# Gathering expert tokens with the operands' roles exchanged: token rows stationary, the one-hot moving

### What does this kernel compute?

```python
SEQ, D_MODEL, N_EXPERTS, TOP_K, D_EXPERT, DEPTH = 256, 1024, 16, 2, 512, 2

def reference(x, ...):
    for l in range(DEPTH):
        ...
        x = layer_norm(DN_ALPHA * x + merged @ w_out[l], ln1_g[l], ln1_b[l])
        y = grouped_moe(x, router_w, router_bias, exp_w_gate[l], exp_w_up[l], exp_w_down[l])
        x = layer_norm(DN_ALPHA * x + y, ln2_g[l], ln2_b[l])

def grouped_moe(x, router_w, router_bias, w_gate, w_up, w_down):
    ...                          # comb (token x expert): two weights per token
    for e in range(N_EXPERTS):
        h = jax.nn.silu(xt @ w_gate[e]) * (xt @ w_up[e])
        y = y + comb[:, e:e + 1] * (h @ w_down[e])
```

### Which lines change?

The gather is turned round: a 128x128 block of the token rows is the stationary operand, the one-hot of two pairs (256 slots) moves, and the result has a feature per partition, which is what the gate and up matmuls read. For two pairs that is 32 matmuls of 256 columns, where there were 16 of 512 and 16 transposes. The transposes and ScalarE's copy between are gone; the results go from PSUM to `xgT` in four copies for two pairs. `xt_hi` and `xt_lo` are written in block order, so ScalarE and VectorE read `x_tok` with a stride of four elements. VectorE makes one-hots for four experts at a time. For the first two pairs, the half that token tile 0 gives is computed early, and gate matmuls wait for each of the four results by itself; `residual(1, 0)` moves behind the first up matmuls. The order of scatter and slot matmuls, and the banks, are changed with it.

```diff
-FIXED = [("rp1", 2), ("rq", 3), ("XGA0", 0), ("XGB0", 1), ("XTA0", 0), ("XTB0", 1), ("SC0", 1)] + [(f"Y{i}", 4 + i) for i in range(4)]
+FIXED = [("XB00", 0), ("XB01", 1), ("XA00", 2), ("XA01", 3), ("rp1", 6), ("rq", 7), ("SC0", 0)] + [(f"Y{i}", 4 + i) for i in range(4)]
 for _i in range(PAIRS):
-    _a, _b, _c, _d = ((2, 3, 0, 1), (0, 1, 3, 2))[_i % 2]
+    _a, _b = ((2, 3), (0, 1))[_i % 2]
     FIXED += [(f"G{_i}", _a), (f"U{_i}", _b)]
     if _i + 1 < PAIRS:
-        FIXED += [(f"SC{_i + 1}", _a), (f"XGA{_i + 1}", _c), (f"XGB{_i + 1}", _d)]
-    FIXED += [(f"HT{_i}", _a)]
-    if _i + 1 < PAIRS:
-        FIXED += [(f"XTA{_i + 1}", _c), (f"XTB{_i + 1}", _d)]
-    FIXED += [(f"DA{_i}", _b), (f"DB{_i}", _a)]
+        FIXED += [(f"SC{_i + 1}", 0)]
+    if _i % 2 and _i + 1 < PAIRS:
+        FIXED += [(f"XA{_i // 2 + 1}{_j}", 2 + _j) for _j in range(2)]
+    FIXED += [(f"HT{_i}", 1)]
+    if _i % 2 and _i + 1 < PAIRS:
+        FIXED += [(f"XB{_i // 2 + 1}{_j}", 2 + _j) for _j in range(2)]
+    FIXED += [(f"DA{_i}", _a), (f"DB{_i}", _b)]
...
-        xg = o_mla[:, :, :].rearrange("p a b -> p (a b)")
-        xgT = mv[:, :, :].rearrange("p a (b c) -> p (a b) c", c=P)
+        xgT = [o_mla, mv[:, :, :].rearrange("p t (a c) -> p (t a) c", c=T)]
         hs, hh = [zs[:, 2 * i:2 * i + 2, :].rearrange("p a b -> p (a b)") for i in range(2)]
         hT_pair = pt[:, :, :].rearrange("p a b -> p (a b)")[:, 0:512]
         scat = onehot[:, 0:512].rearrange("p (q c) -> p q c", q=2)
-        G = onehot[:, 512:768].rearrange("p (t c) -> p t c", t=TT)
+        G = onehot[:, 512:1024].rearrange("p (t c) -> p t c", t=TT)
...
-                def gather_tile(o, t, half):
-
-                    c = slice(512 * half, 512 * half + 512)
-                    pe.matmul(o[:, :], G[:, t, :], xt_hi[:, t, c], start=t == 0, stop=False, skip_group_check=True)
-                    return pe.matmul(o[:, :], G[:, t, :], xt_lo[:, t, c], start=False, stop=t == TT - 1, skip_group_check=True)
-
-                def gather(names):
-
-                    for half, (o, done) in enumerate(names):
-                        for t in range(TT):
-                            mm = gather_tile(o, t, half)
-                        mm.then_inc(done, 1)
+                def gather_block(o, j, b, t, start, stop):
+
+                    for part, xs in enumerate((xt_hi, xt_lo)):
+                        mm = pe.matmul(o[:, j * T:(j + 1) * T], xs[:, t, b * P:(b + 1) * P], G[:, t, :],
+                                       start=start and part == 0, stop=stop and part == 1, skip_group_check=True)
+                    return mm
+
+                def gather(q, half):
+
+                    for i in range(2):
+                        name = f"X{'AB'[half]}{q}{i}"
+                        o = claim(pe, name)
+                        for j in range(2):
+                            for t in range(TT):
+                                mm = gather_block(o, j, 4 * half + 2 * i + j, t, t == 0, t == TT - 1)
+                        mm.then_inc(full(name), 1)
...
-                first = [claim(pe, f"XG{c}0") for c in "AB"]
-                for half in range(2):
-                    gather_tile(first[half], 0, half)
+                for name, b in (("XB00", 4), ("XB01", 6), ("XA01", 2), ("XA00", 0)):
+                    o = claim(pe, name)
+                    for j in range(2):
+                        gather_block(o, j, b + j, 0, j == 0, False)
...
-                def turn_gathered(o, half):
-                    for c in range(4):
-                        mm = turn(o[:, c * P:(c + 1) * P], xg[:, 512 * half + c * P:512 * half + (c + 1) * P])
-                    return mm
...
-                for half, c in enumerate("AB"):
+                for half in range(2):
                     pe.wait_ge(ev["xt_lo_made"], since("xt_lo_made") + (2 + half))
-                    gather_tile(first[half], 1, half).then_inc(full(f"XG{c}0"), 1)
-                for half, c in enumerate("AB"):
-                    landed(pe, f"XG{c}0")
-                    turn_gathered(claim(pe, f"XT{c}0"), half).then_inc(full(f"XT{c}0"), 1)
-                residual(1, 0)
+                    for i in range(2):
+                        name = f"X{'AB'[half]}0{i}"
+                        for j in range(2):
+                            mm = gather_block(view(name), j, 4 * half + 2 * i + j, 1, False, j == 1)
+                        mm.then_inc(full(name), 1)
...
+                            if part == 0 and i % 2 == 0 and k % 2 == 0:
+                                landed(pe, f"X{'AB'[k // 4]}{i // 2}{k % 4 // 2}")
                             for odd in range(2):
+                                c = P * (i % 2) + CAP * odd
                                 if k == 0:
                                     w = [weights_e(part, DK, F), None] if odd == 0 else [w[0], weights_e(part + 1, DK, F)]
-                                mm = pe.matmul(o[CAP * odd:CAP * odd + CAP, :], xgT[:, k, CAP * odd:CAP * odd + CAP], w[odd][:, k, :],
+                                mm = pe.matmul(o[CAP * odd:CAP * odd + CAP, :], xgT[k // 4][:, k % 4, c:c + CAP], w[odd][:, k, :],
...
-                    for c in "AB":
-                        landed(pe, f"XT{c}{i}")
+                    more = i + 1 < PAIRS
                     both(claim(pe, f"G{i}"), 0, 6 * i - 2).then_inc(full(f"G{i}"), 1)
                     if i == 0:
-                        pe.wait_ge(ev["g_made"], since("g_made") + 1)
-                        slots(claim(pe, "SC0")).then_inc(full("SC0"), 1)
+                        slots(0)
                     both(claim(pe, f"U{i}"), 2, 6 * i).then_inc(full(f"U{i}"), 1)
-                    if i:
-                        scatter(i - 1)
-                    if i + 1 < PAIRS:
-                        pe.wait_ge(ev["g_made"], since("g_made") + (i + 2))
-                        slots(claim(pe, f"SC{i + 1}")).then_inc(full(f"SC{i + 1}"), 1)
-                        gather([(claim(pe, f"XG{c}{i + 1}"), full(f"XG{c}{i + 1}")) for c in "AB"])
+                    if i == 0:
+                        residual(1, 0)
+                    elif i % 2 and more:
+                        scatter(i - 1, 0, 1)
+                        slots(i + 1)
+                        gather(i // 2 + 1, 0)
+                    else:
+                        scatter(i - 1, 0)
...
-                    if i + 1 < PAIRS:
-                        for half, c in enumerate("AB"):
-                            landed(pe, f"XG{c}{i + 1}")
-                            turn_gathered(claim(pe, f"XT{c}{i + 1}"), half).then_inc(full(f"XT{c}{i + 1}"), 1)
-
-                    if i == PAIRS - 1:
+                    if i % 2 and more:
+                        gather(i // 2 + 1, 1)
+                    elif i:
+                        scatter(i - 1, 1)
+                    if not more:
                         residual(1, 1)
+                    elif i % 2 == 0:
...
-                    act.activation(xt_hi[:, t, c], x_tok[:, t, c], ACT.Copy).then_inc(ev["xt_hi_made"], 1)
+                    act.activation(blocks(xt_hi[:, t, c]), by_block(x_tok[:, t, c]), ACT.Copy).then_inc(ev["xt_hi_made"], 1)
...
-                def turn_order(i):
-
-                    for half, c in enumerate("AB"):
-                        o = arrived(act, f"XG{c}{i}")
-                        act.activation(xg[:, 512 * half:512 * half + 512].rearrange("q (k p) -> q k p", k=4),
-                                       o[:, :].rearrange("q (p k) -> q k p", k=4), ACT.Copy).then_inc(free(f"XG{c}{i}"), 1)
-
-                turn_order(0)
+                def gathered_block(q, half, i):
+
+                    name = f"X{'AB'[half]}{q}{i}"
+                    o = arrived(act, name)
+                    act.activation(xgT[half][:, 2 * i:2 * i + 2, :], halves(o[:, :]), ACT.Copy).then_inc(free(name), 1)
+
+                gathered_block(0, 0, 0)
+                gathered_block(0, 0, 1)
+                gathered_block(0, 1, 1)
...
-                    dve.tensor_tensor(xt_lo[:, t, c], x_tok[:, t, c], xt_hi[:, t, c].bitcast(F32), ALU.subtract)\
+                    dve.tensor_tensor(blocks(xt_lo[:, t, c]), by_block(x_tok[:, t, c]), blocks(xt_hi[:, t, c].bitcast(F32)), ALU.subtract)\
...
-                    return dve.tensor_tensor(G[:, t, :].rearrange("p (o c) -> p o c", o=2),
-                                             cst[:, C_SLOT:C_SLOT + CAP].unsqueeze(1).broadcast_to([P, 2, CAP]),
-                                             slot[:, t, e:e + 2].unsqueeze(2).broadcast_to([P, 2, CAP]), ALU.is_equal)
+                    return dve.tensor_tensor(G[:, t, :].rearrange("p (o c) -> p o c", o=4),
+                                             cst[:, C_SLOT:C_SLOT + CAP].unsqueeze(1).broadcast_to([P, 4, CAP]),
+                                             slot[:, t, e:e + 4].unsqueeze(2).broadcast_to([P, 4, CAP]), ALU.is_equal)
```

(64 more changed lines are left out.)

### Where does the old version spend its time?

The page is one execution under the profiler, slowest core; times in us unless marked ns, Lnnn a source line. Parts: engine busy times, 40 slices in busy tenths (PEclk is TensorE's granted clock), DMA queues, the critical chain, the costliest instruction groups (busy, mean ns, idle before and its releaser), DMA issues.

```text
span 1135.1 us, 18395 instructions
## 1 busy us (share of the span) xinstructions
PE 1088.0 (96%) x7746; PEld 763.2 (67%) x7746; DVE 514.0 (45%) x1043; ACT 408.9 (36%) x765; POOL 20.8 (2%) x20
## 2 busy tenths in 40 slices
PE   7999999999999999999899999999999899999996
PEld 6998898988854444444389979888896544444442
DVE  5675765467662111111267667654584711111113
ACT  5457564546212111111244566544471211111112
POOL 0001000000000000000000010000010000000000
PEclk9999999999998999999989999999999999999998
DMA  8641622325597999999926325422257979999993
GB/s 283 225 152 44 223 76 77 144 79 178 193 387 299 425 427 426 425 428 427 414 80 220 134 62 183 143 79 76 75 187 288 387 301 428 426 429 427 426 427 161
DMA packets 63416, 291.55 MB, mean 257 GB/s; under 512 B 3773, under 2 KB 7141, under 8 KB 42341
## 3 DMA queue, kind: packets, MB, share of 16 engines
q1 hardware_dynamic: 62240, 286.01, 63.4%
q10 hardware_dynamic: 1093, 4.34, 1.0%
HBM read 289.29 MB, written 1.05 MB: 256 GB/s over the span
## 4 chain that ended last, share of the span: by engine, by line
PE 91%; DVE 3%; issue 2%; ACT 2%; DMA 1%; POOL 1%; POOLq 0%; SPq 0%; ACTq 0%; DVEq 0%
PE bank L1084 20%; PE bank L642 10%; PE bank L653 10%; PE bank L1124 10%; PE bank L657 10%; PE bank L953 5%; PE bank L600 5%; PE bank L775 3%; PE bank L594 2%; PE bank L1003 2%; PE bank L1058 1%; PE bank L803 1%; PE bank L1004 1%; PE bank L1059 1%; PE bank L802 1%
## 5 line engine op out<-in xcount | busy, mean ns | idle before, releaser
L657 PE MATMUL bank<-xh,W_lo 128*128 128x256 f32 x1008 | 147.2, 286 | 0.0
L657 PEld LDWEIGHTS bank<-xh,W_lo 128*128 128x128 f32 x1008 | 133.4, 194 | 0.1
L1084 PE MATMUL bank<-gdn_body,mv 128*64 128x512 f32 x384 | 126.2, 593 | 0.0
L1644 DVE TENSOR_TENSOR W_lo<-W,w_hi 128x1024 fp32r<-128x1024 f32 (+1 forms) x96 | 93.8, 991 | 10.4 <-ACT w_hi L1235 9.3
L1644 DVE TENSOR_TENSOR W_lo<-W,hi_front 128x1024 fp32r<-128x1024 f32 x62 | 74.2, 1223 | 53.0 <-ACT hi_front L1235 51.8
L1084 PE MATMUL bank<-W,mv 128*64 128x512 f32 x288 | 97.8, 592 | 0.0
L2087 DVE SCALAR_TENSOR_TENSOR zs<-bank,slot_w,zs 128x512 f32<-128x512 f32 x16 | 12.0, 751 | 183.9 <-PE bank L1084 183.9
L642 PE MATMUL bank<-xh,w_hi 128*128 128x256 f32 x576 | 90.0, 292 | 3.4 <-ACT w_hi L1235 3.4
L1235 ACT ACTIVATE w_hi<-W 128x1024 fp32r<-128x1024 f32 (+1 forms) x96 | 79.6, 838 | 22.1 <-PE bank L653 20.2
L653 PE MATMUL bank<-xl,w_hi 128*128 128x256 f32 x576 | 85.4, 284 | 1.5 <-POOL xl L2179 1.5
L1084 PEld LDWEIGHTS bank<-gdn_body,mv 128*64 128x64 f32 x384 | 39.5, 137 | 63.4 <-issue 62.1
(11 more groups left out here) (315 smaller groups left out, 1718.6 us busy)
## 6 DMA issues: line engine op xcount, KB each, us to landing
W<-in_w_in SPq DMA_DIRECT2D x22, 2048.0 KB, 8.6
gdn_body<-in_w_gate SPq DMA_DIRECT2D x12, 2048.0 KB, 15.0
gdn_body<-in_w_up SPq DMA_DIRECT2D x12, 2048.0 KB, 18.3
W<-in_w_down SPq DMA_DIRECT2D x12, 2048.0 KB, 21.9
gdn_body<-in_w_down SPq DMA_DIRECT2D x12, 2048.0 KB, 20.6
W<-in_w_gate SPq DMA_DIRECT2D x10, 2048.0 KB, 18.5
W<-in_w_up SPq DMA_DIRECT2D x8, 2048.0 KB, 18.1
W<-in_w_branch SPq DMA_DIRECT2D x6, 2048.0 KB, 8.5
```

What stands on the lines that cost most here:

```text
L657: mm = pe.matmul(o, lo[:, k, :], a_hi[:, k, :], start=False, stop=k == w_rows(j) - 1)
L1084: mm = pe.matmul(o[CAP * odd:CAP * odd + CAP, :], xgT[:, k, CAP * odd:CAP * odd + CAP], w[odd][:, k, :], start=k == 0, stop=k == DK - 1)
L1644: dve.tensor_tensor(lo_half(i), piece_of_w(i), hi_half(i).bitcast(F32), ALU.subtract).then_inc(ev["lo_made"], 1)
```

### What were the times without the change?

| what | before |
|---|---|
| time, median of 3 runs | 1137.16 us (1136.54 to 1137.88) |
| the profiled execution: its own time / its span | 1136.91 us / 1135.1 us |
| TensorE matmul busy | 1088.0 us, 96% |
| VectorE, ScalarE busy | 514.0 us, 408.9 us |
| DMA, 360 to 390 us, the first layer's experts | 0.99 busy, 416 GB/s |
| DMA, 390 to 550 us | 1.01 to 1.02 busy, 427 to 435 GB/s |
| DMA, 345 to 360 us, the head of that stage | 0.51 busy, 202 GB/s |
| DMA, 1110 to 1120 us, the end of the last pair | 0.53 busy, 211 GB/s |
| first refill of a freed weight buffer issued, first layer | at 358.67 us |
| first down matmul of two neighbouring pairs, second one | at 449.19 us (gate matmuls of that pair at 429.29 us) |
| the same kind of load for the same buffer issued, three pairs apart | at 430.34 and 510.78 us |
| within that pair: gather, 8 matmuls of 512 columns | 445.73 to 447.69 us |
| within that pair: 8 transposes of the gathered rows | from 448.13, 1.14 us |
| granted clock, 330 to 345 / 345 to 360 us | 0.94 / 0.83 |
| fp32r matmuls of 256 columns elsewhere (1008 in a row) | 147.2 us |

### Faster or slower?

The kernel needs nearly the same time, 0.37% more.

| | before | after |
|---|---|---|
| time, median of 10 runs each | 1136.86 us (1135.83 to 1137.88) | 1140.73 us (1140.06 to 1143.65) |
| ratio to before, 95% interval | | 1.0037 [1.0028, 1.0046] |
| span of the profiled execution | 1135.1 us | 1138.9 us |

The account below looks back on a forecast made before the run. The weight stream was taken to limit the expert stage by the last pair, so the head counts most: per layer 1.9 - 0.2 + 0.5 = 2.2 us, two layers 4.4 us, giving 1132.8 us, range 1129.0 to 1136.3 us.

Parts of the forecast that it names:

- the sum of the head: Work before the first refill: dropped copies and transposes and a moved residual matmul gain 1.9 us a layer, less 0.2 us.
- wider one-hots: VectorE's wider one-hots in the head cost about 0.2 us of the refill's gain.
- the stream of expert weights is the limit by the last pair: Expert stage: a pair's loads take about 29.5 us, TensorE 26.8 us, so the last pair's matmuls come late for weights.
- savings of the later pairs come back as waiting: Expert stage: later pairs' savings buy about 0.5 us per layer at most; the rest turns into waiting for weights.
- What a later pair saves: Later pairs of the expert stage: 1.1 us of transposes saved each, less 0.4 us for the gather in smaller pieces.
- the second half of the head's gather: In the head, before the first gate matmuls: it grows from about 1 to about 1.7 us.
- a part of the first gate matmuls would run at the low clock: Head: gate matmuls start near 347 instead of 349.94 us, partly at low clock, so the refill gains 1.9, not 2.9 us.
- The way to slower that I named: Last up and down matmuls: weight waits lower TensorE's clock, 2 to 4 us more per layer, about 1140 us; slower 0.09.

### Why was the prediction wrong?

The main cause of the loss is the order in which the token rows are now prepared. To give the exchanged gather contiguous stationary blocks, ScalarE and VectorE read the rows with a stride of four elements, and these conversions stand on the path through the router to the first gate matmul. They grew from 1.06 to 2.05 us (ScalarE) and from 1.23 to 2.00 us (VectorE) in the first token tile, and from 0.63 to 1.12 and from 0.69 to 1.07 us for each half of the second; by the rows 3.0 us a layer of it is on the path. Put alone into the kernel before, they cost 6.3 us (1143.23 us); with plain reads in the changed kernel and all else kept, so that only the order of the gathered features no longer fits the weights, it took 1136.19 us, 4.5 us less. Without them the change would win 1.8 us in one layer and 1.2 us in the other between the first conversion and the first reload of a freed weight buffer (the first refill), which is less.

Point by point:

- The step that failed was the sum of the head, the work ahead of the first refill: 1.9 us gained a layer, less 0.2 us for wider one-hots. It left out the conversions altogether, although the diff shows their new access patterns and the trace of before shows VectorE waiting 1.12 us for ScalarE's conversion and TensorE 0.94 us for VectorE's last one. The terms it had were right in the first layer and too large in the second. With the conversions put back to plain reads, the stretch from first conversion to first refill was 1.77 and 1.16 us shorter than in the old kernel, against the 1.7 us predicted; the missing term was +3.11 and +2.95 us, and the outcome +1.34 and +1.79 us.
- The step that the stream of expert weights is the limit by the last pair, and that savings of the later pairs come back as waiting, was right. The time from first refill to last down matmuls was 196.02 and 195.85 us before and 195.74 and 195.57 us after, 0.28 us gained a layer (0.5 predicted), although TensorE alone got through it much faster: with half the down weights left out of the stream, the changed kernel needed 187.77 and 187.43 us for the same stretch and 1125.89 us in all, the old one 195.06 us in both layers and 1135.02 us.
- What a later pair saves was undersized: 0.7 us predicted, (2 x 26.81 - 27.82 - 23.82) / 2 = 0.99 us measured. I had taken 0.146 us for a gather matmul of 256 columns from another stage of the kernel; they followed each other by 0.12 us. For the same reason the second half of the head's gather took 1.22 us (348.14 to 349.36 us) and not 1.7. The saving of the later pairs had no effect on the time, as the stream swallows it.
- That a part of the first gate matmuls would run at the low clock was right: those of the first layer took 8.58 us instead of 7.02 us.
- The way to slower that I named, 1140 us by a clock that falls behind the waits for weights, has the measured number and not the cause. In the profiled execution of the changed kernel the clock stayed at 1.00 behind waits of 1.25 and 2.63 us. With plain conversions in the changed kernel it did fall once behind a wait of 2.65 us, and the up matmuls there took 1.7 us longer, so the mechanism exists, but not as the reason for these 3.9 us.

What stays open: the heads and the stream give 1.34 + 1.79 - 0.56 = 2.6 us of the difference. The profiled executions differ by another 1.3 us in the untouched front of the second layer, with a stretch at the low clock behind an idle time that both kernels have. Of the seven kernels profiled, this front took 328.30 to 329.30 us in the four with the exchanged gather and 327.38 to 327.84 us in the three with the old one, so the change may well make it longer. With one profiled execution of each, neither that nor a reason for it is shown; the front of the first layer, just as untouched, varied from 319.63 to 321.90 us in the same executions.

### What carries over to other kernels?

When a change removes a reordering, look for where the reordering went. Here it moved from a copy out of PSUM (the matmul results' memory), which took 0.60 us with the reordering and without it, into conversions on the one path that everything waits for; price every changed access pattern at the place where it stands, even if the instruction count is the same.

Where a stream of weights runs full from its first refill to the end, look first at what comes ahead of that refill. A loss there arrived whole: with the strided conversions put alone into the old kernel the two heads grew by 3.01 and 3.19 us and the time by 6.3 us. A gain arrived less surely: with plain conversions in the changed kernel the heads were 6.1 us shorter in sum and the time 4.5 us, as a stretch at the low clock took some back. Halving a part of the stream, with all the computing kept, is a cheap experiment that shows whether the stream or the computing is the limit.

### What did the runs show that I had not expected?

- A stationary operand read with a stride of four float32 elements made a gather matmul of 256 columns follow its neighbour after 0.24 us instead of 0.12 us. The stride costs on TensorE too: the kernel with it took 1140.78 us, as the changed kernel, but lost the time in the later gathers and not in the head.
- Reading PSUM in another order cost ScalarE nothing in this kernel: its copies of 128x512 gathered values took 0.60 us with a stride of four, and 0.60 us in plain order in the old kernel with the block order alone, while the same stride in SBUF cost 0.49 us for 512 elements.
- Waits of equal length were followed by different clocks: 2.63 us with 1.00 behind it, 2.65 us with 0.50, and an idle time of 1.85 us at the same place with 1.00 in one kernel and 0.50 in the other. The Trainium skill says in "TensorE: Matmul & The Clock Gate", section "What's actually happening", that the same kernel shows different numbers of slow matmuls from run to run, with the phase of the activity monitor at its start. These traces agree in that like gaps were followed by unlike clocks; that the phase is the reason no run here shows. Such stretches are worth 1.3 to 1.7 us each here, a third or more of the effect under study.
